# The top 16 and the picks of two tiles beside the first stream of an expert layer, and the output product in two parts

## The diff under test

- The top 16 and the picks of tiles 3 and 4 leave the second pass. Their scores go to two further PSUM banks, ScalarE copies them and stores them to DRAM; beside the first stream they are loaded again by halves, and VectorE takes their top 16 and picks between groups of dot products. Only tile 0 is picked ahead of the stream.
- The quads of the first expert tile begin four queries earlier, are also spread over the first pick steps, and use two PSUM banks in place of four.
- The output product is issued in two parts: the four attention channels between the two statistics of the layer norm, the four convolution channels after it.
- The second x tile is loaded before the parameters.
- ScalarE scales all four rows of a quad; VectorE took one of the four before.
- The last tile's x rows are loaded, and its first group of adds comes, after the first stream.

The diff, cut to its core:

```diff
@@ -38,8 +39,8 @@
 SLOTS = 8
 XQ = 3
 LAG = 1
-LAG_FROM = 5
-BY_ACT = 3
+LAG_FROM = 1
+BY_ACT = 4
 NEG = -3.0e38
 MASKED = -1.0e30
 
@@ -122,7 +123,7 @@
         items += [("ln", p), ("fence", "att", p)]
         items += [("outhalf", p, u) for u in tiles] + [("wload", n0 + 7)]
         items += [("out", p, u) for u in tiles] + [("wload", n0 + 8), ("outend", p), ("fence", "out", p)]
-        early = [("pickstep", p, u, 0, k) for u in (tiles if p else tiles[:1]) for k in range(PICK_STEPS)]
+        early = [("pickstep", p, u, 0, k) for u in tiles[:1] for k in range(PICK_STEPS)]
         for m in range(UNITS):
             items.append(("query", p, m))
 
@@ -144,24 +145,22 @@
             items += [("fence", "norm", 1), ("pick", 0, tiles[0]), ("peerload", 0)]
             starts.append(len(items))
             continue
-        for u in tiles:
-            items += [("pickstep", p, u, 1, k) for k in range(PICK_STEPS - 1)]
-            items.append(("pick", p, u))
-            if ORDER.index(u) <= 2:
-                items.append(("peerload", ORDER.index(u)))
-        items.append(("fence", "pick", p))
+        items += [("pickstep", p, tiles[0], 1, k) for k in range(PICK_STEPS - 1)]
+        items += [("pick", p, tiles[0]), ("peerload", 2), ("fence", "pick", p)]
     starts.append(len(items))
 
     def groups(pairs):
 
         out = []
         for e, g in pairs:
+            if e == LAST and g == 2:
+                out.append(("add", e, 0))
             out.append(("dots", e, g))
             if g == NGRP - 1 and e != LAST:
                 out.append(("gelu", e))
             if g == 1 and e:
                 out.append(("coef", e - 1))
-            if e == LAST and g:
+            if e == LAST and g > 1:
                 out.append(("add", e, g - 1))
         return out
 
@@ -182,13 +181,12 @@
     second = starts[1]
     mid = items.index(("peerload", 2)) + 1
     early = 2 * NGRP + 6
-    out = items[:second] + spread(items[second:mid], every[:2 * NGRP]) + spread(items[mid:], every[2 * NGRP:early])
+    out = items[:second] + spread(items[second:mid], every[:2 * NGRP]) + items[mid:] + groups(every[2 * NGRP:early])
 
     begin = out.index(("fence", "out", 1))
     assert out.index(("coef", 0)) < begin
     begin = out.index(("query", 1, LAG_FROM))
     places = [i for i, it in enumerate(out) if i > begin and it[0] in ("query", "pickstep", "pick")]
-    places = [i for i in places if out[i][0] == "query" or i > out.index(("queryend", 1))]
     built, mixed, steps = 0, [], []
     for i, it in enumerate(out):
         mixed.append(it)
@@ -230,25 +228,41 @@
     build(0)
     out.append(("peerload", 3))
     beside = left.index((LAST, 2))
-    turned = 0
+    late = {}
+    for u in PASSES[1][1:]:
+        todo = []
+        for half in range(2):
+            todo.append(("scoreload", u, half))
+            todo += [("latetop", u, half, m) for m in range(PH)]
+            todo += [("pickstep", 1, u, half, k) for k in range(PICK_STEPS)]
+        todo[-1] = ("pick", 1, u)
+        late[u] = todo
+    ready = {PASSES[1][1]: left.index((3, 0)) - 3, PASSES[1][2]: left.index((4, 0)) - 3}
+    upto = {u: len(late[u]) for u in late}
+    begun = {PASSES[1][1]: 0, PASSES[1][2]: left.index((3, 0))}
+    taken = 0
     for i in range(NKEY):
         out.append(("chunk", 0, i))
         n = beside * (i + 1) // NKEY - beside * i // NKEY
         for _ in range(n):
+            for u in late:
+                if taken >= begun[u] and late[u]:
+                    share = -(-len(late[u]) // max(1, ready[u] - taken))
+                    out += late[u][:share]
+                    late[u] = late[u][share:]
+            assert not (left[0] == (3, 0) and late[PASSES[1][1]]) and not (left[0] == (4, 0) and late[PASSES[1][2]])
+            taken += 1
             take(1)
             if out[-1][0] == "gelu" and out[-1][1] == 2:
                 out.append(("lastrows",))
             if out[-1] == ("coef", 2):
                 out.append(("split", 2))
-        if ("split", 2) in out[-12:] or (turned == 0 and i >= NKEY // 2 and ("split", 2) in out):
-            if turned == 0 and i >= NKEY // 2:
-                out.append(("turnpicks", 2))
-                turned = 1
-    assert turned and ("coef", 3) in out
+    assert ("coef", 3) in out
     out.append(("split", 3))
     out += [("xadd", 0, s) for s in range(2)]
-    out.append(("turnpicks", 3))
+    out += [("turnpicks", 2), ("turnpicks", 3)]
     out += [("yout", 0, s) for s in range(2)]
+    out.append(("ylast",))
     build(1)
     out += [("chunk", 1, i) for i in range(NKEY)]
     out += [("xadd", 1, s) for s in range(2)]
...
+        def pick_buffers(area, own_small):
+
+            b = Pick(area)
...
+        now_pick = pick_buffers(work, False)
+        late_pick = pick_buffers(late_area, True)
+        late_scores = late_pick.piece(PH * NKEY).rearrange("p (m k) -> p m k", m=PH)
+        late_rest = late_pick.piece(NKEY)
+        late_sv = late_pick.piece(PH * PK).rearrange("p (m k) -> p m k", m=PH)
+        late_si = late_pick.piece(PH * PK, U32).rearrange("p (m k) -> p m k", m=PH)
+        staged = mflat[:, 8 * P:12 * P].rearrange("p (a s k) -> p a s k", a=2, s=2)
+
+        def is_late(p, u):
+
+            return p == 1 and u != PASSES[1][0]
 
...
@@ -669,7 +712,14 @@
 
         def build_bank(it):
 
-            return bank(4 + builds.index(it) % 4)
+            return bank(4 + builds.index(it) % (4 if it[1] else 2))
+
+        def build_bank_free(it):
+
+            n = built(it)
+            if it == ("turnpicks", 1):
+                return n - 1
+            return n - (4 if it[1] else 2)
 
         def loads_upto(n):
 
@@ -840,10 +890,11 @@
                 kind = it[0]
                 if kind == "setup":
                     load_x(xusers[0])
+                    load_x(xusers[1])
                     load_params()
                     load_late_params()
                 elif kind == "norm":
-                    if it != xusers[0] and it not in early_x:
+                    if it not in xusers[:2] and it not in early_x:
                         load_x(it)
                 elif kind == "wload":
                     load_w(it[1])
@@ -1145,25 +1196,33 @@
                 mixT = by_pass(mflat, p)
                 pe.wait_ge(conv_step, (1 + 2 * p) * CC * TAPS)
                 for c in range(CC):
-                    ins = pe.matmul(bank(1)[:, 0:t], mean_ones[:, :], mixT[:, CC + c, 0:t], start=(c == 0),
+                    ins = pe.matmul(bank(6)[:, 0:t], mean_ones[:, :], mixT[:, CC + c, 0:t], start=(c == 0),
                                     stop=(c == CC - 1))
                 ins.then_inc(ln_mm, 1)
+                pe.wait_ge(att_ev, unit(p, att_units(p) - 1))
+                for half in range(2):
+                    for u in PASSES[p]:
+                        out_part(p, u, half, range(CC))
                 pe.wait_ge(ln_act, 7 * p + 1)
                 for c in range(CC):
-                    ins = pe.matmul(bank(2)[:, 0:t], mean_ones[:, :], lnsq[:, c, 0:t], start=(c == 0),
+                    ins = pe.matmul(bank(7)[:, 0:t], mean_ones[:, :], lnsq[:, c, 0:t], start=(c == 0),
                                     stop=(c == CC - 1))
                 ins.then_inc(ln_mm, 1)
 
-            def out_mms(it, half):
-
-                _, p, u = it
+            def out_part(p, u, half, channels):
+
                 ts = slot_in_pass[u][1]
                 wn = p * WPP + 5 + half
                 wait_weights(pe, wn)
-                for c in range(DC):
-                    ins = pe.matmul(bank(2 * ts + half), by_pass(mflat, p)[:, c, ts * P:(ts + 1) * P], wslot(wn)[:, c, :],
-                                    start=(c == 0), stop=(c == DC - 1))
-                ins.then_inc((out_half_mm, out_mm)[half], 1)
+                for c in channels:
+                    ins = pe.matmul(bank(2 * ts + half), by_pass(mflat, p)[:, c, ts * P:(ts + 1) * P],
+                                    wslot(wn)[:, c, :], start=(c == 0), stop=(c == DC - 1), skip_group_check=True)
+                return ins
+
+            def out_mms(it, half):
+
+                _, p, u = it
+                out_part(p, u, half, range(CC, DC)).then_inc((out_half_mm, out_mm)[half], 1)
 
...
@@ -1190,17 +1249,20 @@
                 pe.wait_ge(query_ev, n)
                 if m >= 2:
                     pe.wait_ge(top_done, n - 2)
+                    if p == 1:
+                        pe.wait_ge(spilled, m - 1)
                 for i in range(len(PASSES[p])):
-                    ins = pe.matmul(bank(2 + m % 2)[:, i * P:(i + 1) * P], qh[:, m % 2, i * P:(i + 1) * P],
-                                    keysT[:, m % 2, :], start=(i == 0), stop=True, skip_group_check=True)
+                    b, o = (6, i - 1) if p == 1 and i else (2, i)
+                    ins = pe.matmul(bank(b + m % 2)[:, o * P:(o + 1) * P], qh[:, m % 2, i * P:(i + 1) * P],
```

(124 more changed lines are left out.)

3 lines of the change are left out of this document (2 added, 1 removed).

## The computation

```python
def _layer(x, past_k, past_v, conv_hist, ...):
    h = _rmsnorm(x, norm1_g)
    q, k, v, a, gate = split(h @ w_in)                 # 1024 -> 2560
    att = stick_breaking_attention(q, k, v)            # 8 heads of 64
    c = _dwconv(a * sigmoid(gate), conv_w, conv_b)     # 31 taps, 512 channels
    c = silu(_layernorm(c, conv_ln_g, conv_ln_b))
    x = x + concatenate([att, c]) @ w_out
    x = x + _peer(_rmsnorm(x, norm2_g), ...)

def _peer(h, peer_wq, peer_keys, peer_u, peer_v):      # per token
    qh = (xb @ peer_wq).reshape(tokens, 8, 2, 128)
    s = einsum('thcd,ckd->thck', qh, peer_keys)        # 128 scores per head and half
    sv, si = top_k(s, 16)                              # "top 16"
    cand = sv[:, :, 0, :, None] + sv[:, :, 1, None, :] # 256 sums per head
    top_s, pos = top_k(cand, 16)                       # "pick"
    eidx = take_along_axis(cidx, pos)                  # 128 of 16384 experts per token
    g = softmax(top_s)
    act = gelu(einsum('thkd,td->thk', peer_u[eidx], xb))   # the dot products
    return einsum('thk,thkd->td', g * act, peer_v[eidx])
```

## Where the time went without the edit

| what | value |
| --- | --- |
| median of 3 runs | 2291.45 us (2287.68 to 2297.95) |
| the profiled execution | 2295.86 us |
| its span | 2294.1 us |
| TensorE busy | 1812.2 us (79%) |
| VectorE busy | 1582.9 us (69%) |
| ScalarE busy | 448.0 us (20%) |
| GpSimd busy | 899.5 us (39%) |
| mean granted TensorE clock | 0.864 |
| moved by DMA | 623.83 MB, 272 GB/s over the span |

### One profiled run, no edit

The page is one execution under the profiler, slowest core; times in us unless marked ns, Lnnn a source line. Parts: engine busy times, 40 slices in busy tenths (PEclk is TensorE's granted clock), DMA queues, the critical chain, the costliest instruction groups (busy, mean ns, idle before and its releaser), DMA issues.

```text
span 2294.1 us, 18549 instructions
## 1 busy us (share of the span) xinstructions
PE 1812.2 (79%) x5999; PEld 1253.6 (55%) x5999; DVE 1582.9 (69%) x3419; ACT 448.0 (20%) x1071; POOL 899.5 (39%) x787
## 2 busy tenths in 40 slices
PE   5969872978778787542346999999996599999999
PEld 2445731456656344322245666666665566666666
DVE  0562889867586667999989655665649976666665
ACT  1231020122223112324755000000007610000000
POOL 0000036534344543542445644444422254444442
PEclk9959985967777899775567999999998799999999
DMA  4503447996765586554556999999992489999998
GB/s 154 183 0 132 144 179 263 319 285 207 237 218 173 200 337 220 169 182 135 184 166 202 404 409 409 409 409 409 409 369 99 140 330 409 409 409 409 410 409 335
DMA packets 229801, 623.83 MB, mean 272 GB/s; under 512 B 62591, under 2 KB 71059, under 8 KB 229696
## 3 DMA queue, kind: packets, MB, share of 16 engines
q0 software_dynamic: 110592, 402.70, 47.5%
q1 hardware_dynamic: 118248, 216.79, 25.9%
q10 hardware_dynamic: 864, 3.15, 0.3%
HBM read 611.75 MB, written 11.04 MB: 271 GB/s over the span
## 4 chain that ended last, share of the span: by engine, by line
PE 44%; DVE 17%; ACT 3%; POOL 1%; issue 1%; DMA 1%; ACTq 0%; SPq 0%; DVEq 0%; PEldq 0%
PE ps L1235 39%; DVE rows L1874 6%; PE ps L1221 3%; PE ps L1184 2%; DVE arena L1911 1%; DVE arena L1905 1%; ACT arena L1544 1%; POOL rows L930 1%; ACT arena L1532 1%; DVE arena L1924 1%; DVE h_rows L1905 1%; DVE arena L1909 1%; DVE arena L1789 0%; DVE arena L1796 0%; DVE h_rows L1911 0%
## 5 line engine op out<-in xcount | busy, mean ns | idle before, releaser
L930 POOL DMA_INDIRECT rows<-in_peer_u_dram,idx x640 | 771.5, 1205 | 1236.7 <-DVE dots L1874 813.6
L1874 DVE CUSTOM_DVE_ANT_0 rows<-rows,h_rows 128x1024 f32<-128x1024 f32 x640 | 764.5, 1223 | 274.5 <-DMA rows<-in_peer_u_dram,idx 270.8
L1235 PE MATMUL ps<-arena 128*128 128x512 f32 x2048 | 884.0, 595 | 9.3 <-DMA arena<-in_peer_v_dram 6.7
L1235 PEld LDWEIGHTS ps<-arena 128*128 128x128 f32 x2048 | 605.0, 296 | 286.7 <-issue 12.0
L1221 PE MATMUL ps<-arena 128*128 128x128 f32 x768 | 146.5, 355 | 226.8 <-ACT arena L1544 226.2
L1221 PEld LDWEIGHTS ps<-arena 128*128 128x128 f32 x768 | 130.2, 258 | 242.0 <-issue 236.3
L1924 DVE SCALAR_TENSOR_TENSOR arena<-rows,dots,arena 128x1024 f32<-128x1024 f32 x128 | 164.4, 1284 | 87.3 <-DMA rows<-in_peer_v_dram,idx 86.7
L994 PE MATMUL ps<-arena 128*128 128x512 f32 x400 | 181.8, 614 | 13.2 <-DVE gates L1858 11.8
L930 POOL DMA_INDIRECT rows<-in_peer_v_dram,idx x128 | 123.9, 968 | 129.8 <-DVE arena L1924 112.3
L1184 PE MATMUL ps<-arena 128*128 128x256 f32 (+1 forms) x512 | 154.2, 458 | 2.3 <-ACT arena L1463 2.3
L994 PEld LDWEIGHTS ps<-arena 128*128 128x128 f32 x400 | 78.2, 199 | 108.1 <-issue 94.2
(11 more groups left out here) (182 smaller groups left out, 1446.4 us busy)
## 6 DMA issues: line engine op xcount, KB each, us to landing
arena<-in_peer_v_dram SPq DMA_DIRECT2D x256, 512.0 KB, 6.8
arena<-in_w_in_dram SPq DMA_DIRECT2D x10, 2048.0 KB, 10.3
arena<-in_peer_wq_dram SPq DMA_DIRECT2D x8, 2048.0 KB, 9.8
rows<-in_peer_u_dram,idx POOLq DMA_INDIRECT x640, 9.5
arena<-in_w_out_dram SPq DMA_DIRECT2D x4, 2048.0 KB, 10.0
arena<-in_cache_k_dram SPq DMA_DIRECT2D x64, 128.0 KB, 7.1
arena<-in_cache_v_dram SPq DMA_DIRECT2D x32, 256.0 KB, 5.1
arena<-in_x_prompt_dram SPq DMA_DIRECT2D x8, 512.0 KB, 5.1
```

The source lines that it names most:

```text
L930: nc.gpsimd.indirect_dma_start(rows[:, (row + k) % SLOTS, :], None, table[0], bass.IndirectOffsetOnAxis(ap=idx[:, n * GRP + k:n * GRP + k ...
L1235: ins = pe.matmul(bank(2 * s + half), coefs[:, s, :, i], vring[:, n % VRING, 512 * half:512 * (half + 1)], start=(i == 0), stop=False, ski ...
L1874: v.tensor_tensor_reduce(rows[:, r % SLOTS, :], rows[:, r % SLOTS, :], h_rows[:, e % 2, :], 1.0, 0.0, ALU.mult, ALU.add, dots[:, n * GRP + ...
```

## Forecast, written ahead of the run

VectorE was taken to bound the work from the second pass's queries to the first stream, TensorE both streams. Terms of -110, -9, -8, -3 and +25 us gave about -105 us: 2187 us, range 2145 to 2240.

## Measured

Run time stayed within half a per cent, up by 0.49%.

The changed kernel took 2307.03 us (median of 5, 2298.65 to 2307.53), beside 2296.16 us for the kernel before (5 runs, 2287.68 to 2303.67). The ratio is 1.0049, with a 95% interval of 1.0025 to 1.0073: slower by half a per cent, where 105 us less were forecast. The profiled execution of the changed kernel is the fastest of its five (span 2296.9 us), so the two traces differ by 2.8 us in all; what matters is where they differ inside.

The account below looks back on a forecast made before the run.

Parts of the forecast that it names:

- VectorE bounds the queries and picks, and loses 130 us: Between the second pass's queries and the first stream: VectorE sets the pace, and moving top 16 and picks takes 130 us off.
- 110 us are gained: Ahead of the first stream: of VectorE's 130 us, 110 us become time gained, with ScalarE and TensorE then close to bounding.
- In the first stream VectorE's load grows from 271 to 405 us and gives 25 us back: First stream: dot products of 271 us become about 405 us beside 442 us of gathers, run over, and cost 25 us.
- The second build: Building the second pair of tiles: loses 13 us of VectorE's multiplies, gains 5 us of adds; 3 us gained.
- fuller ScalarE work: In building the second pair: ScalarE more fully used, counted without its own figure within the 3 us gained.
- The quads ahead of the first stream save 6 us: Before the first stream: tile 1's quads save VectorE 32 x 0.2 us, 6 us.
- Early x: Loading of x: the earlier x tile gains about 9 us.
- split product: Output product: issuing it split gains about 8 us over two passes.
- the 4 groups that the forecast saw moving ahead: Ahead of the first stream: 3 to 4 groups of dot products move ahead, as part of the 110 us gained.

## Looking back

### Why the prediction was wrong

The forecast was 2187 us, 105 us faster; the kernel became 11 us slower. The main cause of the measured outcome is a loop in line between TensorE and ScalarE in the stretch of the queries. In each step TensorE's query matmuls, ScalarE's copy of the query, its Abs and Relu for the next quads, its scaling of the present ones, and TensorE's quads (the one-hot products for four tokens each) followed each other, and the next query waited for them. The change took away the work of VectorE that had hidden this, and put 24 quads in place of 11 into the stretch. It lasted 244 us (212 before), with VectorE busy in 121 and TensorE waiting 89 us for ScalarE; when only ScalarE's scaling was put a step earlier, the same work took 155 us, with 21 us of such waits, and the kernel 2223.1 us. How the 32 us of growth divide between the 13 quads more and the relief of VectorE, no run took apart.

- **VectorE bounds the queries and picks, and loses 130 us.** Right: it was busy 394 us from the first query to the first stream before, and 267 us after.
- **Of this, 110 us are gained, as ScalarE and TensorE "come close to bounding".** This is the step that failed. The three stretches ahead of the first stream (the queries, the picks with the dot products behind them, and the quads of tile 2) fell by 14 us. The next bound was looked for in busy time, and by busy time there was room: 153 us of TensorE and 106 us of ScalarE in 244. But the two worked in turns. The loop could be read from plan() and from the trace of before: there too a quad's matmuls waited for the scaling, and ScalarE for the query. It cost little as long as VectorE was slower and only 11 of the 32 quads stood among the queries: with the order mended in the kernel before, the time fell only from 2293.3 to 2276.2 us. With the loop opened in the changed kernel, the three stretches took 329 us, 103 less than the 432 before. That is near the 110 forecast, but it took an edit that the forecast did not have.
- **In the first stream VectorE's load grows from 271 to 405 us and gives 25 us back.** Wrong, on the safe side: the stream took 445 us before and 444 after, and VectorE was busy 362 us in it (263 before). The 271 us were the stream less the waits, all of VectorE's work and not the dot products alone (256 us). VectorE's waits for gathers fell from 171 to 66 us, and the matmuls stayed back to back. Two loads of 362 and 444 us with eight row slots between them did overlap. Little room was left: with four more groups of dot products moved into the stream, they ran over its end and TensorE waited 16.8 us for them.
- **The second build (the quads of tiles 0 and 3, between the streams) gains 3 us.** Wrong in sign: the stretch between the streams grew from 131 to 149 us. VectorE's saving was no gain, since ScalarE, with four rows to scale, set a period of 1.65 us a quad against 1.38 before. With one row given back to VectorE the stretch took 138.5 us and the kernel 2293.4 us, 14 us less by the medians and 10 by the ratios. The row was named in the forecast ("fuller ScalarE work"), but not priced: 0.33 us a row and 0.58 us of copy with their gaps were in the trace. The other 8 us are near what VectorE had more to do in this stretch, four adds (5 us) and three quads (5 us), both of which it had done inside the first stream before; this is read from the traces, and no run tried it.
- **The quads ahead of the first stream save 6 us.** The forecast names tile 1, but the row that moved is one of tile 2's quads; tile 1's were scaled by ScalarE before too. Wrong in sign: tile 2's quads went from 88 to 96 us, and to 92 with the row given back.
- **Early x 9 us, split product 8 us.** Right where they act: the first projection started at 19.45 us in place of 29.28, and the first gather, which stands behind pass 0, at 298.1 in place of 315.9 us. By the first query of the second pass none of it is left, 835.1 against 835.6 us. This point moves by some 10 us between traces of equal code: in the four further kernels that have the changed kernel's order of work up to here it comes at 839.7 to 847.3 us, and in the kernel before with ScalarE's scaling put a step earlier, which acts only later, at 826.8 us. By then VectorE had done 188 rows of dot products in place of 172, since the fixed number of groups is spread over a shorter list; these are the 4 groups that the forecast saw moving ahead, and 16 rows at 1.3 us are 21 us. That this is where the 18 us went is argued from the counts; no run took it apart.

The Trainium skill ("Trainium Architecture — The Big Picture", section "Inside one NeuronCore") says that each engine has its own instruction stream, and that the engines meet only through semaphores. The trace agrees, and shows the other side of it: a copy that waited 5.07 us for TensorE held up a scaling, for which TensorE then waited 4.25 us.

The six groups of dot products between tile 0's pick and the quads of tile 2 are a second new wait: TensorE stood 31.8 us for the last of them in the changed kernel, and 39.0 us with the loop opened. With four of them moved into the stream on top of that, this wait fell by 23 us, and the traces show 20 us of it again later.

What stays open: 8 of the 18 us between the streams, which are read from the traces only, and where the 17.9 us of the trunk went.

### What to carry to other kernels

When the bounding engine is relieved, ask of the rest not how busy they are but in what order they wait for each other: two engines at 63% and 43% in turns are a bound. Follow one period of the new loop through each engine's own order, and put what another engine waits for ahead of what waits for that engine. And work moved off one engine for balance has to be priced at the period of the engine that takes it, stage by stage.

### What the runs showed of the hardware

GpSimd's issues of gathers became slower beside the moved work. Its groups in the first stream of the kernel before, and then of the changed kernel (1267 to 1697 us):

```profile
L930 POOL DMA_INDIRECT rows<-in_peer_u_dram,idx x205 | 201.2, 981 | 217.0 <-DVE dots L1874 211.5 <-issue 5.5
```

```profile
L981 POOL DMA_INDIRECT rows<-in_peer_u_dram,idx x197 | 255.1, 1295 | 156.9 <-DVE dots L1999 118.8 <-issue 38.1
```

One issue took 1.30 us in place of 0.98, and it cost nothing, since GpSimd still had 157 us of waits and the stream's matmuls ran back to back. Every trace with the moved work in the first stream has it, 1.22 to 1.32 us a gather. In the second stream of the changed kernel, which has no top 16 and no picks, the mean was 1.01 us; beside the top 16 in the queries of the kernel before it was 1.40 us. And seven issues in a burst, 0.30 us apart, took 1.01 us on average (changed kernel, from 298 us). This speaks for VectorE's instructions and against the bursts, but no run takes it apart. The Trainium skill ("SBUF — State Buffer", section "Terms") tells of a pair of ports that VectorE and GpSimd share under an exclusive lock, where the loser blocks for the whole instruction; the longer issues would agree with it, but no run here shows the lock.

A second thing not expected: the mean granted clock in the stretch of the queries rose from 0.79 to 0.91 when the loop was opened and TensorE stood 21 us for ScalarE in place of 89, and TensorE's busy time for the same 547 matmuls fell from 152.7 to 130.2 us. Of the 89 us by which the stretch shortened, 67 are the waits and 22 are this.
